# Deferred rope tables, activation loads from two queues, and LayerNorm steps alternating with output tiles

### What does this kernel compute?

```python
def layer_retention_mla(x, pos, ...):
    proj = rms_norm(x, norm_g) @ w_in          # rq, rk, rv, cq, ckv, krope, gate
    rq, rk = rope(rq, pos), rope(rk, pos)      # cos/sin tables from positions
    ret = rms_norm(retention_chunkwise(rq, rk, rv), ret_norm_g)
    k = rms_norm(concat(k_nope, k_rope)); k_rope part = rope(., pos)
    att = causal_attention_blocked(q, k, v)
    mix = concatenate([ret, att]) * silu(gate)
    return x + mix @ w_out

def layer_conformer_conv(x, norm_g, w_in, conv_w, conv_b, ln_g, ln_b, w_out):
    a, b, gate = split(rms_norm(x, norm_g) @ w_in, 3)
    u = causal_depthwise_conv31(a * sigmoid(b)) + conv_b
    u = silu(layer_norm(u, ln_g, ln_b))
    return x + (u * silu(gate)) @ w_out
```

### Which lines change?

Three parts. (1) The computation of the rope tables becomes a function that is called after the first latent sweep; it uses the same four `craw` buffers, now under their own tokens, and the barrier behind it is gone. (2) `load_act` issues every other DMA from ScalarE's queue. (3) In the last stage `ln_group` and `out_group` become generators: one output tile of group g, then two steps of the LayerNorm of group g+1 (16 statistics steps, then 16 normalizing ones); the sums of the LayerNorm get PSUM banks 6 and 7 of their own.

```diff
@@ -688,23 +688,28 @@
             r2 = craw_ring.items[1][0][:, 0:256].rearrange("p (b f) -> p b f", b=4)
             rf = craw_ring.items[2][0][:, 0:256].rearrange("p (b f) -> p b f", b=4)
             ri = craw_ring.items[3][0][:, 0:256].bitcast(I32).rearrange("p (b f) -> p b f", b=4)
-            RT = Tok("ropetmp")
-            for (cs, sn, inv_t, half) in ((cosm, sinm, invm, 32), (cosr, sinr, invr, 64)):
+            RTL = [it[1] for it in craw_ring.items]
+
+            class _RT:
+                pass
+        if True:
+            def rope_tables():
+              RT = RTL[0]
+              for (cs, sn, inv_t, half) in ((cosm, sinm, invm, 32), (cosr, sinr, invr, 64)):
                 for q8 in range(8):
                     bs = slice(q8 * 4, q8 * 4 + 4)
                     tt("dve", rr[:, :, :half], posf[:, bs].unsqueeze(2).to_broadcast([128, 4, half]),
-                       inv_t[:, :half].unsqueeze(1).to_broadcast([128, 4, half]), ALU.mult, [CONST, RT], [RT])
+                       inv_t[:, :half].unsqueeze(1).to_broadcast([128, 4, half]), ALU.mult, [CONST] + RTL, RTL)
                     for (dst, shift) in ((sn, 0.0), (cs, 0.25)):
-                        ts("dve", r2[:, :, :half], rr[:, :, :half], 1.0 / (2 * math.pi), shift, ALU.mult, ALU.add, [RT], [RT])
-                        cp("dve", ri[:, :, :half], r2[:, :, :half], [RT], [RT])
-                        cp("dve", rf[:, :, :half], ri[:, :, :half], [RT], [RT])
-                        tt("dve", r2[:, :, :half], r2[:, :, :half], rf[:, :, :half], ALU.subtract, [RT], [RT])
-                        ts("dve", rf[:, :, :half], r2[:, :, :half], 0.5, None, ALU.is_gt, None, [RT], [RT])
-                        tt("dve", r2[:, :, :half], r2[:, :, :half], rf[:, :, :half], ALU.subtract, [RT], [RT])
-                        ts("dve", rf[:, :, :half], r2[:, :, :half], -0.5, None, ALU.is_lt, None, [RT], [RT])
-                        tt("dve", r2[:, :, :half], r2[:, :, :half], rf[:, :, :half], ALU.add, [RT], [RT])
-                        act(dst[:, bs, :], r2[:, :, :half], AF.Sin, [RT], [ROPE, RT], scale=2 * math.pi)
-            kb.barrier()
+                        ts("dve", r2[:, :, :half], rr[:, :, :half], 1.0 / (2 * math.pi), shift, ALU.mult, ALU.add, RTL, RTL)
+                        cp("dve", ri[:, :, :half], r2[:, :, :half], RTL, RTL)
+                        cp("dve", rf[:, :, :half], ri[:, :, :half], RTL, RTL)
+                        tt("dve", r2[:, :, :half], r2[:, :, :half], rf[:, :, :half], ALU.subtract, RTL, RTL)
+                        ts("dve", rf[:, :, :half], r2[:, :, :half], 0.5, None, ALU.is_gt, None, RTL, RTL)
+                        tt("dve", r2[:, :, :half], r2[:, :, :half], rf[:, :, :half], ALU.subtract, RTL, RTL)
+                        ts("dve", rf[:, :, :half], r2[:, :, :half], -0.5, None, ALU.is_lt, None, RTL, RTL)
+                        tt("dve", r2[:, :, :half], r2[:, :, :half], rf[:, :, :half], ALU.add, RTL, RTL)
+                        act(dst[:, bs, :], r2[:, :, :half], AF.Sin, RTL, [ROPE] + RTL, scale=2 * math.pi)
 
         ckpt(1)
         PG = pre_groups()
@@ -719,6 +724,7 @@
         norm_pass(xT, 0, PG, g_a, hT, hT_tok[:4])
         ckpt(2)
         lat_sweep(3584, g_kva, PG, hT_tok[:4], lat_s, 0)
+        rope_tables()
         ckpt(3)
         krope_sweep(range(15), tokP, 0)
         ckpt(4)
@@ -904,7 +910,8 @@
         def load_act(src, ncols_total, groups, src_col0=0):
             for gi, (c0, n) in enumerate(groups):
                 for c in range(16):
-                    dma("sp", hT[:, c, c0:c0 + n], src[c * 128:(c + 1) * 128, src_col0 + c0:src_col0 + c0 + n], writes=[hT_tok[gi]])
+                    dma("sp" if c % 2 == 0 else "act", hT[:, c, c0:c0 + n], src[c * 128:(c + 1) * 128, src_col0 + c0:src_col0 + c0 + n],
+                        writes=[hT_tok[gi]])
 
         def resid_evac(res_src, res_col0, dst, dst_col0):
             def f(cc, gi, c0, n, pss, pst_):
@@ -994,8 +1001,8 @@
             def ln_group(g):
                 gs = slice(g * 512, (g + 1) * 512)
                 mg, mgtoks = mg_ring.next()
-                pm, pmtok = PS.next()
-                pq, pqtok = PS.next()
+                pm, pmtok = psum[6], ptok[6]
+                pq, pqtok = psum[7], ptok[7]
                 for c in range(16):
                     dma("sp", vg[:, c, :], v_s[c * 128:(c + 1) * 128, gs], writes=[VG[c]])
                     vb, vbtok = st_ring.next()
@@ -1004,6 +1011,7 @@
                     act(sq[:], vg[:, c, :], AF.Square, [VG[c]], [sqtok])
                     mm(pm[:], ones_bf[:], vb[:], c == 0, c == 15, [vbtok, CONST], [pmtok])
                     mm(pq[:], ones_bf[:], sq[:], c == 0, c == 15, [sqtok, CONST], [pqtok])
+                    yield
                 act(mean[:], pm[:], AF.Copy, [pmtok], [MEAN], scale=1.0 / 2048)
                 tt("dve", m2[:], mean[:], mean[:], ALU.mult, [MEAN], [M2])
                 stt(lrs[:], pq[:], 1.0 / 2048, m2[:], ALU.mult, ALU.subtract, [pqtok, M2], [LRS])
@@ -1016,7 +1024,8 @@
                     g1, G1 = g1_ring.next()
                     dma("sp", g1[:], gate1_s[c * 128:(c + 1) * 128, gs], writes=[G1])
                     tt("dve", mg[:, c, :], sl[:], g1[:], ALU.mult, [SL, G1], [mgtoks[c]])
-                return g, mg, mgtoks
+                    yield
+                LNRES[g] = (g, mg, mgtoks)
 
             def out_group(g, mg, mgtoks):
                 ev_f = resid_evac(x1_s, 128, outT, 0)
@@ -1025,14 +1034,27 @@
                     for k in range(16):
                         mm(pss[:], wout[:, k, m * 128:(m + 1) * 128], mg[:, k, :], k == 0, k == 15, [WOUT[m // 2], mgtoks[k]], [pst_])
                     ev_f(m, g, g * 512, 512, pss, pst_)
-
-            prevg = None
+                    yield
+
+            LNRES = {}
+            for _ in ln_group(0):
+                pass
             for g in range(4):
-                cur = ln_group(g)
-                if prevg is not None:
-                    out_group(*prevg)
-                prevg = cur
-            out_group(*prevg)
+                go = out_group(*LNRES[g])
+                gl = ln_group(g + 1) if g < 3 else iter(())
+                o_alive = l_alive = True
+                while o_alive or l_alive:
+                    if o_alive:
+                        try:
+                            next(go)
+                        except StopIteration:
+                            o_alive = False
+                    for _ in range(2):
+                        if l_alive:
+                            try:
+                                next(gl)
+                            except StopIteration:
+                                l_alive = False
     except _Stop:
         for st_ in reversed(open_stacks):
             st_.close()
```

### Where does the old version spend its time?

The page is one execution under the profiler, slowest core; times in us unless marked ns, Lnnn a source line. Parts: engine busy times, 40 slices in busy tenths (PEclk is TensorE's granted clock), DMA queues, the critical chain, the costliest instruction groups (busy, mean ns, idle before and its releaser), DMA issues.

```text
span 7274.1 us, 81674 instructions; the slowest of 8 cores (7215.8 to 7274.1 us)
## 1 busy us (share of the span) xinstructions
PE 4520.8 (62%) x23274; PEld 2204.6 (30%) x23584; DVE 1462.5 (20%) x3997; ACT 1703.5 (23%) x3442; POOL 466.2 (6%) x697
## 2 busy tenths in 40 slices
PE   0246552965565664777677777537468898894435
PEld 0024330432353552222222222113124444441112
DVE  4222222012343442111111111001121101101221
ACT  0210002111111112555555555400020000012110
POOL 0000000000111110000000000000000000002120
PEclk9978775997777876788787777778779999997778
DMA  0611126220303001000000000234651211236223
GB/s 7 174 33 16 24 40 177 64 47 17 43 11 44 10 12 46 14 18 18 18 21 16 17 17 16 42 83 109 142 160 27 39 30 30 40 62 120 83 85 97
DMA packets 479451, 375.70 MB, mean 52 GB/s; under 512 B 164832, under 2 KB 384096, under 8 KB 478432
## 3 DMA queue, kind: packets, MB, share of 16 engines
q1 hardware_dynamic: 313696, 288.66, 13.6%
q0 software_dynamic: 165312, 81.79, 9.0%
HBM read 367.59 MB, written 84.54 MB: 62 GB/s over the span
## 4 chain that ended last, share of the span: by engine, by line
PE 52%; DMA 18%; DVE 12%; issue 8%; ACT 7%; POOL 2%; SPq 1%; DVEq 1%; ACTq 0%; POOLq 0%
PE ps L351 50%; DMA xs<-xT 4%; DMA xsc<-xT 3%; DMA xsd<-x_s 3%; DMA hTc<-mix_s 2%; DVE rp L361 2%; DMA wt<-a_w_in 2%; PE ps L355 1%; ACT ptile L358 1%; POOL vg L361 1%; DMA xsc<-x_s 1%; ACT sq L358 1%; DVE b L361 1%; DVE dg L361 1%; SPq L270 1%
## 5 line engine op out<-in xcount | busy, mean ns | idle before, releaser
L351 PE MATMUL ps<-hTc,wtc 128*128 128x512 bf16 (+1 forms) x4772 | 962.2, 362 | 288.3 <-DVE evc L361 194.5
L351 PE MATMUL ps<-wt,hT 128*128 128x256 bf16 (+1 forms) x5696 | 831.8, 317 | 166.9 <-DMA wt<-a_w_in 166.9
L358 ACT ACTIVATE ptile<-ps,kbias_sb,kscale 128x512 bf16<-128x512 f32 (+1 forms) x960 | 664.5, 710 | 277.6 <-PE ps L351 274.7
L351 PEld LDWEIGHTS ps<-wt,hT 128*128 128x128 bf16 x5696 | 619.8, 117 | 317.3 <-issue 169.9
L351 PEld LDWEIGHTS ps<-hTc,wtc 128*128 128x128 bf16 x4864 | 454.3, 100 | 793.1 <-issue 333.4
L351 PE MATMUL ps<-u,dg 128*128 128x512 bf16 x1944 | 464.8, 400 | 92.3 <-DVE dg L361 90.2
L319 PE MATMUL ps<-sq,ones_bf 128*128 128x512 bf16 (+2 forms) x220 | 116.1, 529 | 620.7 <-ACT sq L317 411.5
L351 PE MATMUL ps<-hT,wt 128*128 128x512 bf16 (+2 forms) x2138 | 443.3, 369 | 25.1 <-DMA wt<-a_w_in 12.9
L351 PE MATMUL ps<-mg,wout 128*128 128x512 bf16 x1003 | 239.0, 392 | 228.1 <-DVE evd L361 226.9
L351 PE MATMUL ps<-ptile,ones_bf 128*128 128x512 bf16 (+1 forms) x960 | 369.7, 386 | 15.1 <-issue 7.3
L351 PE MATMUL ps<-qrT,kropeT 64*128 64x512 bf16 (+1 forms) x960 | 372.1, 388 | 8.0 <-issue 3.8
(11 more groups left out here) (136 smaller groups left out, 4171.6 us busy)
## 6 DMA issues: line engine op xcount, KB each, us to landing
xs<-xT SPq DMA_DIRECT2D x224, 256.0 KB, 3.3
wt<-a_w_in POOLq DMA_DIRECT2D x34, 1024.0 KB, 16.1
xsc<-x_s SPq DMA_DIRECT2D x128, 256.0 KB, 4.8
wtc<-c_w_in POOLq DMA_DIRECT2D x24, 1024.0 KB, 11.0
cqnb<-cqn_s SPq DMA_DIRECT2D x136, 128.0 KB, 2.5
gate_s<-stg SPq DMA_DIRECT2D x128, 128.0 KB, 1.8
xsc<-xT SPq DMA_DIRECT2D x64, 256.0 KB, 3.3
x_s<-evc SPq DMA_DIRECT2D x64, 256.0 KB, 2.0
```

What stands on the lines that cost most here:

```text
L351: return kb.op("pe", lambda e: e.matmul(ps_ap, lhsT=lhsT, rhs=rhs, start=start, stop=stop), reads, writes)
L358: return kb.op("act", lambda e: e.activation(out=out, in_=in_, func=func, **kw), reads, writes)
```

### How fast was the old version?

| what | value |
|---|---|
| timed runs | 7558.94 and 7277.01 us, median 7417.97 |
| profiled execution, its own time | 7275.69 us |
| its span, slowest core (the eight: 7215.8 to 7274.1) | 7274.1 us |
| busy over the span | PE 62%, PEld 30%, DVE 20%, ACT 23%, POOL 6% |
| chain that ended last | PE 52%, DMA 18%, DVE 12%, issue 8%, ACT 7%, POOL 2% |
| mean granted TensorE clock | 0.805 |
| first load of x for the norm pass issued | 179.75 us |
| latent sweep of the earlier tokens ends, rotary-key sweep begins | about 474 us |
| last stage begins | about 6612 us |
| addition on the first output tile of group 0, end of the preceding LayerNorm | 6796.91 us |
| start of the x1 load behind it in the chain; the same behind the LayerNorm of group 3 | 6798.06; 7120.81 us |
| 6850 to 6900 us: PE busy, granted clock | 25.42 of 50 us, 0.76 |

### What happened to the run time?

Run time went up by 1.4%.

The changed kernel is slower by a small amount. Its profiled execution took 7360.6 us against 7275.69 us, and the ratio to the kernel before is 1.0135 with a 95% interval of 1.0069 to 1.0202, so it is slower, while a loss of just over 2% is not quite ruled out. All the difference, and a little more, lies in the last stage. From its first load of `v` (6613.6 us before, 6605.1 us after, each on the slowest core) to the end, the stage took 660.5 us before and 754.0 us after: 93.5 us more. Over the eight cores of the two profiled executions it took 649 to 674 us before (mean 660) and 753 to 762 us after (mean 756), while it began at the same time, 6586 and 6584 us on the mean.

The account below looks back on a forecast made before the run. Where the change acts, chains of waits and not a busy engine were taken to bound the kernel. Sum: 7276 - 5 (tables) - 8 (activation loads) + 35 (last stage) = 7298 us, 8 times in 10 between 7225 and 7355.

Parts of the forecast that it names:

- Rope tables: Tables deferred behind the latent sweep: TensorE stops for the same 128 us before the rotary-key sweep; gain about 5 us.
- Activation loads from two queues: 80 loads, 2.2 us each, still wait for each other; only seams between the five groups overlap; gain about 8 us.
- Last stage: Output tiles alternating with LayerNorm steps: 174 us a group against 161 before; three groups lose about 39 us, a little less.
- A statistics step: Last stage, LayerNorm sums: tile, addition, issues, load, square and last sum run serially, about 12 us, 96 a group.
- mean and root: Last stage, between the statistics and normalizing steps of a group: 9 us a group.
- A normalizing step: Last stage: 2 x 3.88 + 0.69, about 8.5 us, VectorE, GpSimd, ScalarE, VectorE in series; eight steps 69 us.
- The strongest way to slower: Last stage: lower clock in statistics steps, v's loads behind stores; 15 us a step, about 7420 us; chance of slower 0.04.
- The way to 7160 us: Last stage: loads land ahead of need, a group takes about 125 us; chance of faster by over 2% 0.04.

### Why the prediction named the right mechanism and missed the size

The forecast was 7298 us, with a range from 7225 to 7355 us. The kernel took 7360.6 us in its profiled execution and 7357.4 us in its fastest one: 1.35% slower (interval 0.69% to 2.02%), where +0.3% was forecast.

**Main cause.** In the last stage one output tile now alternates with two steps of the next group's LayerNorm. SyncE's queue holds, in this order, the store of the tile and then the two loads of `v` that the next LayerNorm sums need. The store waits for the tile, TensorE meets the sums ahead of the next tile, and so tile, addition, store, load, cast and sums run one after the other. A group took 190.7 us in place of 161.4. With the loads of `v` alone issued two tiles ahead, the half of a group that computes the sums fell from 110 to 59 us, and the last stage from 756 to 591 us (660 us in the kernel before). With the last stage alone put back as before, the ratio to the kernel before was 0.9991 (0.9935 to 1.0048).

**Rope tables: the forecast was about 5 us gained by moving them, so no overlap.** Right in kind. The tables took 128 us before the move and 129 us after it, TensorE stood 136 us in front of the first rotary key, and that key's transpose came 1.6 us earlier on the slowest core and no earlier on the mean of eight. VectorE's order, not the barrier, held the tables on the path. TensorE got one block of rotary keys ahead and not two. Three of the constant loads at the start took 20.7 us in place of 6.8; that this ate the 5 us is likely, not shown.

**Activation loads from two queues: the forecast was about 8 us gained where one column group ends and the next begins.** The reason was right (every load of a column group waits for the one before it, on whatever queue), the gain was mostly not there: 176.6 us against 174.7 on the slowest cores, 174 against 178 on the mean of eight.

**Last stage: 174 us a group forecast, 190.7 measured.** This is the step that failed, in both of its halves.
- A statistics step (one output tile and the loads, casts, squares and sums for two chunks of `v`): 12 us forecast, 13.6 measured. The load was put at 3.3 us and took 4.4 on the mean, with a second load of `v` and one of x1 issued right behind it. For the sums only the last was counted, at 0.5 us; all four stand in front of the tile and took 1.8. The tile was put at 16 x 0.392 = 6.3 us, and that was too much: the records of matmuls overlap, and the tile took 5.3 us from its first matmul to the addition. So one error hid a part of two others, which is luck. The forecast's own terms, besides, add up to 12.5 us and not 12. Eight steps took 107 us (in the first such group) where 96 had been summed; mean and root took 6.3 us where 9 had been put.
- A normalizing step (one output tile and two chunks normalized): 8.5 us forecast from four operations in series, 9.6 measured. The sum left out that the gate loads stand behind the tile's store too, and that one of each two multiplies therefore starts 0.7 to 1.7 us after its other input is ready (but for the first pair of a group). With the gate loads moved ahead the step was 8.5 us, the forecast number. Eight steps took 77.7 us where 69 had been summed.

16.7 us a group too little, three times, is 50 us of the 62 that the sum missed. The 13 us that the first two parts were to give are most of the rest: on the mean of eight cores the last stage began 2 us earlier than before.

**The strongest way to slower** that the prediction named was the clock at its lower level with loads queued behind stores, 15 us a step and 78 us for the other half of a group, about 7420 us. Its own figures give less: 8 x 15 + 78 = 198 us a group, 37 more than before, three times, so about 7387 us. The 7360 us measured are most of the way there, and the clock was not at the lower level throughout: its mean was 0.74 in the half with the sums, and a tile between the sums began with matmuls 0.43 us apart and ended with some 0.22 us apart. **The way to 7160 us**, loads that land ahead of need, was turned down rightly for this change, and is nearly what the kernel did once they were issued ahead: the slowest core of the die with the higher clock took 7190 us (median), against 7278 us in the kernel before.

**What stays open.** How much of the loss is the lower clock by itself. Fourteen more matmuls in each wait raised the mean clock of the half from 0.74 to 0.85 and shortened the last stage from 756 to 743 us, but a part of the wait was left and the clock was still not at its upper level throughout. An upper estimate: at the 0.216 us between matmuls of a stretch at the upper level, the 20 matmuls of a step would take 4.3 us in place of the 6.7 measured from the first sum to the end of the tile, 2.4 us a step or some 58 us in 24 steps.

### What carries over to other kernels?

When two streams of work are interleaved, interleave their loads one or two steps earlier than their arithmetic: a load that stands in a queue behind a store inherits the store's whole wait. Walk once around the new loop (who waits for whom, in every engine's order, each load and store too) and sum the ring; for its terms take durations from stretches with the same traffic and the same TensorE duty, not the means of the denser loop before. For a run of matmuls take the time from the first start to the last end: the mean record times their number counts overlaps twice (6.3 us where the tile had taken 3.6 to 5.5). And work that is moved later hides behind other engines only if its own engine's order lets their next step pass: 129 us of VectorE work stayed 129 us of waiting.

### What did the runs show of the hardware?

The granted clock followed the waits more closely than expected: the same 16 + 4 matmuls a step ran at 0.74 with the loads behind the store and at 0.95 with them ahead, and the 16 matmuls of an output tile took 4.9 us on the mean in the one and 4.0 us in the other, without any change to them. Filling a part of the wait with other matmuls lifted the mean to 0.85 and brought the tile to 4.7 us.

The records of matmuls that follow each other overlap: at the upper level a record of an output matmul lasted 0.38 us and the next began 0.22 us after it; at the lower level it was 0.63 and 0.43 us. A load of `v` of 256 KB, with a second one and one of x1 issued right behind it, took 3.2 to 5.6 us until the cast could start.
